# Hybrid streaming encoder layer: weight chunks of the last FFN tile placed in freed memory, its products spread over eight banks

**Profiler page.** The page is one execution under the profiler, slowest core; times in us unless marked ns, Lnnn a source line. Parts: engine busy times, 40 slices in busy tenths (PEclk is TensorE's granted clock), DMA queues, the critical chain, the costliest instruction groups (busy, mean ns, idle before and its releaser), DMA issues.

```text
span 1729.6 us, 34806 instructions; the slowest of 8 cores (1704.8 to 1729.6 us)
## 1 busy us (share of the span) xinstructions
PE 1350.0 (78%) x11635; PEld 1007.7 (58%) x11792; DVE 592.4 (34%) x1267; ACT 852.6 (49%) x1846; POOL 229.0 (13%) x253
## 2 busy tenths in 40 slices
PE   3567745687678868997998798979997898899865
PEld 1445633466456646674766576747674676657653
DVE  3324144225523362444244324342324224331211
ACT  3356543335353545464546555656565646566110
POOL 2112110220021003100300030003000210003020
PEclk9768967889899989998999999989999999999957
DMA  7989999464334424542444244314432343316655
GB/s 196 127 87 123 121 108 165 119 166 159 102 119 155 138 87 142 167 130 76 155 157 131 80 140 149 113 66 147 147 115 81 110 134 99 114 42 151 211 197 193
DMA packets 96410, 225.69 MB, mean 130 GB/s; under 512 B 40560, under 2 KB 47344, under 8 KB 95728
## 3 DMA queue, kind: packets, MB, share of 16 engines
q1 hardware_dynamic: 73904, 199.16, 36.6%
q0 software_dynamic: 22336, 24.30, 12.8%
HBM read 235.99 MB, written 28.52 MB: 153 GB/s over the span
## 4 chain that ended last, share of the span: by engine, by line
PE 55%; DMA 12%; issue 11%; DVE 9%; ACT 9%; SPq 1%; ACTq 0%; DVEq 0%; POOL 0%; POOLq 0%
PE bank L742 14%; PE bank L760 10%; PE bank L657 6%; PE bank L674 5%; PE bank L656 4%; DMA wr<-wff_bf 4%; PE bankM L581 3%; PE bankM L515 3%; DMA w_out_lru<-w_out 3%; ACT rl L1022 2%; DMA stg_in<-w_in 2%; PE bankM L579 2%; DVE xc L1145 2%; DMA x<-xp_all 1%; DVE ff_sb L1382 1%
## 5 line engine op out<-in xcount | busy, mean ns | idle before, releaser
L984 ACT ACTIVATE PT<-bank 128x512 bf16<-128x512 f32 x576 | 337.3, 596 | 278.2 <-PE bank L657 223.1
L742 PE MATMUL bank<-xn2T,wr 128*128 128x256 bf16 (+1 forms) x2304 | 283.2, 282 | 60.0 <-ACT rl L1022 39.6
L760 PE MATMUL bank<-wr,hid 128*128 128x256 bf16 x2176 | 285.0, 278 | 36.6 <-DMA wr<-wff_bf 15.5
L742 PEld LDWEIGHTS bank<-xn2T,wr 128*128 128x128 bf16 x2304 | 223.3, 104 | 98.8 <-issue 72.9
L674 PEld LDWEIGHTS bank<-V,PT 128*128 128x128 bf16 x2176 | 173.3, 101 | 153.5 <-issue 44.4
L760 PEld LDWEIGHTS bank<-wr,hid 128*128 128x128 bf16 x2176 | 207.0, 100 | 74.8 <-issue 47.1
L674 PE MATMUL bank<-V,PT 128*128 128x129 bf16 x2176 | 219.3, 226 | 23.2 <-DVE oln L1251 21.7
L657 PE MATMUL bank<-qrT,krT 128*128 128x512 bf16 x544 | 214.4, 394 | 17.0 <-ACT PT L984 5.1
L1464 POOL TENSOR_TENSOR hid<-rl 128x512 bf16<-128x512 f32 (+1 forms) x144 | 147.7, 1026 | 426.7 <-ACT rl L1022 426.5
L1022 ACT ACTIVATE rl<-bank 128x512 f32<-128x512 f32 (+1 forms) x144 | 82.6, 573 | 228.8 <-PE bank L742 228.8
L656 PE MATMUL bank<-qlatT,KT 128*128 128x512 bf16 x395 | 156.4, 396 | 30.4 <-ACT PT L984 26.9
(11 more groups left out here) (177 smaller groups left out, 1814.4 us busy)
## 6 DMA issues: line engine op xcount, KB each, us to landing
wr<-wff_bf SPq DMA_DIRECT2D x288, 512.0 KB, 3.8
x_in<-xp_all SPq DMA_DIRECT2D x33, 512.0 KB, 3.8
wff_bf<-w_ffn POOLq DMA_DIRECT2D x16, 1024.0 KB, 16.2
x<-xp_all SPq DMA_DIRECT2D x16, 512.0 KB, 4.5
y_own<-ff_sb SPq DMA_DIRECT2D x16, 512.0 KB, 2.8
stg_in<-w_in SPq DMA_DIRECT2D x8, 720.0 KB, 5.4
V<-cckv POOLq DMA_DIRECT2D x16, 256.0 KB, 7.5
ckv_p<-kv_f SPq DMA_DIRECT2D x33, 64.0 KB, 1.6
```

The lines of the kernel that those rows point to most:

```text
L742: ins = pe.matmul(bank[F][:, f2 * n:(f2 + 1) * n], t.wr[c % 3][:, ch, f2 * 128:(f2 + 1) * 128], t.xn2T[:, ch, 0:n], start=ch == 0, stop=ch ...
L760: ins = pe.matmul(bank[F][:, tt * 256:(tt + 1) * 256], t.hid[:, fc, tt * 128:(tt + 1) * 128], t.wr[c % 3][:, fc % 8, :], start=fc == 0 and ...
L984: act.activation(t.PT[u % 3][:, 0:n], src, AF.Exp, scale=ATTN_SCALE).then_inc(s["s_P"], 1)
```

**Old kernel.**

| what | value |
|---|---|
| time, median of 3 runs | 1722.92 us (1718.07 to 1806.28) |
| profiled execution, its own time | 1731.35 us |
| profiled execution, span of the slowest core | 1729.6 us (cores 1704.8 to 1729.6) |
| PE busy / ACT / DVE / POOL | 78% / 49% / 34% / 13% |
| loads `wr<-wff_bf` | 288 of 512 KB, median 3.8 us from issue to landing |
| tile 7, down half, first wait for its weights | from 1592.6 us |
| tile 7, last down matmul ends | 1638.2 us |
| tile 8, first matmul | 1639.5 us |
| tile 8, last down matmul ends | 1721.1 us |

**Task.**

```python
# one layer, D_MODEL = 1024, D_FF = 4096, BATCH = 4, SEQ = 4096, 32 running streams with 32 frames
xn = rms_norm(x, g_pre_mix)
x_lru, gate, c_q, c_kv, k_r = jnp.split(xn @ w_in, ...)
y_lru = rglru(causal_conv(x_lru)) * jax.nn.gelu(gate)      # recurrence
o_mla = chunk-causal latent attention over 8 heads, key rank 128 + 32
mix = jnp.concatenate([y_lru, o_mla], axis=-1) @ w_out
x = x + rms_norm(mix, g_post_mix)
hid = jax.nn.relu(rms_norm(x, g_pre_mlp) @ w_up)
ff = jnp.square(hid) @ w_down
x = x + rms_norm(ff, g_post_mlp)
```

**Patch.** Tile 8 (`LAST`) no longer takes all its weights through the ring. Its chunks 0 to 21 go to 22 places `wt` that overlie memory of other streams: 10 in weights and buffers of the front end, 4 in the recurrence's, 8 in the attention's keys, values and queries. The first 10 are loaded between the steps of the last recurrence, the other 12 between the steps of the last `mix`. Chunks 22 to 24 use the ring, chunks 25 to 31 reload the places of chunks 0 to 6 once those up steps are over. The up products of tile 8 go round four banks and each down quarter has a bank of its own, the relu results alternate between the halves of `rl`, and the last `mix` is placed in the first 0.7 of the down half of tile 7 instead of 0.9.

```diff
 NDN = 35
+NFRONT, NRECUR, NATTN = 10, 4, 8
+NTAIL = NFRONT + NRECUR + NATTN
+LAST = 8
+UP_BANKS = (0, 6, 7, 4)
+DOWN_BANKS = (5, 1, 2, 3)
...
                 ff(i, (p - 1) // 2)
-    for tok, i in order(("m", 0, NMIX, 0.0, 0.9), ("w", NUP, NDN, 0.0, 1.0)):
+    for tok, i in order(("m", 0, NMIX, 0.0, 0.7), ("w", NUP, NDN, 0.0, 1.0)):
         mix(i, NOWN) if tok == "m" else ff(i, 7)
...
     return 2 if k < 8 else 1
+def chunk_place(c):
+    n = c - 32 * LAST
+    if n < 0:
+        return c % 3, c // 3, True
+    if n < NTAIL:
+        return n, 0, False
+    if n < NTAIL + 3:
+        return (c - NTAIL) % 3, (c - NTAIL) // 3, True
+    return n - NTAIL - 3, 1, False
...
+    t.front_off = [sb_ptr[0] + 4096 * n for n in range(5)]
     t.w_in_bf = sb("w_in_bf", [128, 8, NIN], BF16)
...
     t.W_comb = sb("W_comb", [128, 8, D], BF16)
+    t.front_off.append(sb_ptr[0])
     t.W_ql = sb("W_ql", [128, 2, 8, 128], BF16)
...
+    t.attn_off = [sb_ptr[0] + 4096 * n for n in range(6)]
     t.KT = sb("KT", [128, NX * 128], BF16)
...
+    t.front_off += [sb_ptr[0] + 4096 * n for n in range(4)]
     t.x_in = [sb(f"x_in{i}", [128, D], F32) for i in range(2)]
...
     t.xl_p = sb("xl_p", [128, 4, 3 + 256], F32)
+    t.lru_off = [sb_ptr[0]]
     t.xc = sb("xc", [128, 4, 256], F32)
...
     t.qr_s = nc.alloc_sbuf_tensor_at("qr_s", [128, 8, 32], F32, offset=tr_off + 1024)
+    t.lru_off += [tr_off, sb_ptr[0], sb_ptr[0] + 4096]
     t.t_i = sb("t_i", [128, 4, 256], F32)
...
     t.y_lruT = [sb(f"y_lruT{i}", [128, 4, 128], BF16) for i in range(2)]
+    t.attn_off += [sb_ptr[0], sb_ptr[0] + 4096]
     t.qlatT = [sb(f"qlatT{i}", [128, 8, 128], BF16) for i in range(2)]
...
+    t.wt = [nc.alloc_sbuf_tensor_at(f"wt{n}", [128, 8, 256], BF16, offset=off)
+            for n, off in enumerate(t.front_off + t.lru_off + t.attn_off)]
+    assert len(t.wt) == NTAIL
     t.bank = [nc.alloc_psum_tensor(f"bank{i}", [128, 512], F32) for i in range(4)]
...
 ]
+SEMS += [f"d_wt{n}" for n in range(NTAIL)]
...
+    def chunk(c):
+        pl, turn, ring = chunk_place(c)
+        pe.wait_ge(s[f"d_wr{pl}" if ring else f"d_wt{pl}"], 16 * (turn + 1))
+    def chunk_tile(c):
+        pl, _, ring = chunk_place(c)
+        return t.wr[pl] if ring else t.wt[pl]
     def ff(i, k):
...
             c = 32 * k + i
+            out = bank[UP_BANKS[i % 4] if k == LAST else F]
             if i == 0:
...
                     pe.wait_ge(s["s_prodc_dve"], 8)
-            else:
+            elif k < LAST:
                 pe.wait_ge(s["s_rl"], 16 * k + i)
-            pe.wait_ge(s[f"d_wr{c % 3}"], 16 * (c // 3 + 1))
+            elif i >= 4:
+                pe.wait_ge(s["s_rl"], 16 * k + i - 3)
+            chunk(c)
+            w = chunk_tile(c)
             for f2 in range(2):
                 for ch in range(8):
-                    ins = pe.matmul(bank[F][:, f2 * n:(f2 + 1) * n], t.wr[c % 3][:, ch, f2 * 128:(f2 + 1) * 128], t.xn2T[:, ch, 0:n],
+                    ins = pe.matmul(out[:, f2 * n:(f2 + 1) * n], w[:, ch, f2 * 128:(f2 + 1) * 128], t.xn2T[:, ch, 0:n],
                                     start=ch == 0, stop=ch == 7)
...
             dq, sub = down_step(i)
-            j = 4 * dq + sub // 2
-            c = 32 * k + NUP + j
-            if sub == 0:
+            c = 32 * k + NUP + 4 * dq + sub // 2
+            out = bank[DOWN_BANKS[dq] if k == LAST else F]
+            if sub == 0 and k < LAST:
                 pe.wait_ge(s["s_rl"], 16 * k + 16)
...
             if sub % 2 == 0:
-                pe.wait_ge(s[f"d_wr{c % 3}"], 16 * (c // 3 + 1))
+                chunk(c)
             if dq == 0:
                 pe.wait_ge(s["s_hid"], 16 * k + 2 * sub + 2)
+            w = chunk_tile(c)
             for fl in range(4):
...
                 for tt in range(nb):
-                    ins = pe.matmul(bank[F][:, tt * 256:(tt + 1) * 256], t.hid[:, fc, tt * 128:(tt + 1) * 128], t.wr[c % 3][:, fc % 8, :],
+                    ins = pe.matmul(out[:, tt * 256:(tt + 1) * 256], t.hid[:, fc, tt * 128:(tt + 1) * 128], w[:, fc % 8, :],
                                     start=fc == 0 and tt == 0, stop=fc == 31 and tt == nb - 1)
...
             act.wait_ge(s["s_up"], 16 * k + i + 1)
-            act.wait_ge(s["s_hid"], 16 * k + i)
-            act.activation(t.rl[:, 0:2 * n], bank[F][:, 0:2 * n], AF.Relu).then_inc(s["s_rl"], 1)
+            if k < LAST:
+                act.wait_ge(s["s_hid"], 16 * k + i)
+                act.activation(t.rl[:, 0:2 * n], bank[F][:, 0:2 * n], AF.Relu).then_inc(s["s_rl"], 1)
+            else:
+                act.wait_ge(s["s_hid"], 16 * k + max(0, i - 1))
+                act.activation(t.rl[:, i % 2 * 256:i % 2 * 256 + 256], bank[UP_BANKS[i % 4]][:, 0:256], AF.Relu).then_inc(s["s_rl"], 1)
         elif i < NUP + 32:
...
                 dve.tensor_copy(t.ff_sb[:, 0:nb, dq * 256:(dq + 1) * 256],
-                                bank[F][:, 0:256 * nb].rearrange("p (t d) -> p t d", t=nb)).then_inc(s["s_ffcp"], 1)
+                                bank[DOWN_BANKS[dq] if k == LAST else F][:, 0:256 * nb].rearrange("p (t d) -> p t d", t=nb)).then_inc(s["s_ffcp"], 1)
         elif i == NUP + 32:
...
                 pool.wait_ge(s["s_wd"], 16 * k)
-            r = t.rl[:, 0:2 * n].rearrange("p (f t) -> p f t", f=2)
+            r0 = 256 * (i % 2) if k == LAST else 0
+            r = t.rl[:, r0:r0 + 2 * n].rearrange("p (f t) -> p f t", f=2)
             pool.tensor_tensor(t.hid[:, 2 * i:2 * i + 2, 0:n], r, r, ALU.mult).then_inc(s["s_hid"], 1)
...
                 sp.wait_ge(s["s_wd"], 16 * k + j - NUP + 1)
-        sp.dma_start(out=t.wr[c % 3][:].rearrange("p c n -> p (c n)"), in_=t.wff_bf[c % 32]).then_inc(s[f"d_wr{c % 3}"], 16)
+        src = c % 32 if c < 32 * LAST else NTAIL + c - 32 * LAST
+        sp.dma_start(out=t.wr[c % 3][:].rearrange("p c n -> p (c n)"), in_=t.wff_bf[src]).then_inc(s[f"d_wr{c % 3}"], 16)
+    def tail_load(n):
+        if n == 0:
+            sp.wait_ge(s["s_gmm"], NOWN + 1)
+        elif n == NFRONT:
+            sp.wait_ge(s["s_y"], NOWN + 1)
+        elif n == NFRONT + NRECUR:
+            sp.wait_ge(s["s_PV"], UBASE[NOWN])
+        elif n >= NTAIL + 3:
+            sp.wait_ge(s["s_up"], 16 * LAST + n - NTAIL - 2)
+        pl = n % (NTAIL + 3)
+        sp.dma_start(out=t.wt[pl][:].rearrange("p c n -> p (c n)"), in_=t.wff_bf[n]).then_inc(s[f"d_wt{pl}"], 16)
...
     def lru(k, q):
+        if q == NOWN - 1 and 2 <= k < 2 + NFRONT:
+            tail_load(k - 2)
         if k == 16 and q == SAMPLE:
...
                 w_load(c)
+        elif j == NOWN and k < 13:
+            tail_load(NFRONT + k - 1)
...
         nb = tile_blocks(k)
-        if i < NUP:
+        if i < NUP and k < LAST:
             w_load(32 * k + i + 3)
-        elif i < NUP + 32:
+        elif i < 32 - NTAIL - 3:
+            tail_load(NTAIL + 3 + i)
+        elif NUP <= i < NUP + 32 and k < LAST:
             dq, sub = down_step(i)
-            c = 32 * k + NUP + 4 * dq + sub // 2 + 3
-            if sub % 2 and c < 32 * 9:
-                w_load(c)
+            if sub % 2:
+                w_load(32 * k + NUP + 4 * dq + sub // 2 + 3)
         elif i == NUP + 34:
...
```

**Estimate beforehand.** The prediction took one TensorE chain, tile 8 with nothing beside it (81.6 us), to bound the kernel's end. Tile 8 saves 43 us, early loads cost 1, late loads 10: -32 us, so 1691 us, between 1675 and 1710 us.

**After the run.** The edit saved 2.6% of the run time.

The changed kernel takes 1679.60 us (median), against 1722.92 us before. The ratio is 0.9742, with a 95% interval from 0.9711 to 0.9774: 2.6% faster, about 44 us. The profiled execution after took 1677.04 us, with a span of 1675.5 us on its slowest core, core 5 (the cores take 1656.7 to 1675.5 us). Both medians are of five executions (for the kernel before too, where the table says 3), and the ratio leaves out the two slow ones of each kernel, which is why the range of the kernel before reaches 1806.28 us.

What follows compares the result with a forecast made beforehand.

Steps and rivals of the forecast that it cites:

- two waits leave one chain: In tile 8, four banks take the relu off TensorE's chain and 22 chunks in place take the loads off.
- the clock returns: In tile 8, if PE is dense: up steps at 1.05 us instead of 1.87 us at half clock.
- within 2%: Outcome for the whole kernel: time within 2% of the kernel before, chance 0.51.
- faster by over 2%: Outcome for the whole kernel: more than 2% faster than the kernel before, chance 0.44.
- Tile 8: Last stretch of TensorE before norm and store: about 39 us instead of 81.6 us, 43 us less.
- 5 us of half clock: Allowance within the 39 us of tile 8 for TensorE running at half clock: 5 us.
- 2 us for evictions: Allowance within the 39 us of tile 8 for evictions: 2 us.
- the products themselves: In tile 8: up half 16 x 1.05 = 17 us, down half 128 matmuls at 0.119 us, 15 us.
- 16.1 us of idle time: Up half of tile 8 before: PE idles 16.1 of 35 us for the relu and a weight load.
- The first 10 chunks: Loaded in period 15, where the DMA rings idle for a time (1 GB/s): 1 us lost.
- The 12 chunks beside the last mix: Loads in the down half of tile 7: about 2.2 us a chunk, tile 7 ends near 1649 us, 10 us given back.
- The feared way to slower: Late loads starve tile 7 for 30 us, half clock through tile 8, ring loads 15 us behind: 1738 us; slower, chance 0.05.

**Why the prediction was right, and which terms were off.**

**The cause.** The kernel became 44 us faster because tile 8, the last FFN tile, which runs on TensorE with nothing beside it, fell from 82.8 to 30.5 us (means of eight cores). Two things happened there together: TensorE no longer waits for the relu or for weights, and its clock stayed at 2.4 GHz (granted clock 1.00) where it had been at 1.2 GHz (0.50) in most of the up half and 0.7 to 0.8 in the down half. The 52 us divide into 30 us of idle time (31.6 us before, 1.4 us after) and 22 us of products that run faster (51.2 us busy before, 29.1 us after). About 7 us are given back in tile 7, whose down half took 51.9 us instead of 45.0 us beside 12 of the moved loads.

**Neither part is worth much alone.** With the eight banks alone tile 8 took 6.6 us less, and the kernel was 0.4% faster. With the weights in freed memory alone it took 20.4 us less, and the kernel was 0.7% faster.

| tile 8, mean of eight cores | us | TensorE busy, us | idle, us | clock, up half | clock, down half |
|---|---|---|---|---|---|
| kernel before | 82.8 | 51.2 | 31.6 | 0.53 | 0.76 |
| banks alone | 76.2 | 43.0 | 33.2 | 0.76 | 0.81 |
| places alone | 62.4 | 45.1 | 17.2 | 0.54 | 0.90 |
| both | 30.5 | 29.1 | 1.4 | 1.00 | 1.00 |

Added up the two parts give 27 us of tile 8, where both together took off 52.3 us. So 25 us come only when both waits are gone. With banks alone the up half could take a chunk of weights about every 1 us, and the ring of three can't bring them: the relu wait turned into a wait for weights, the idle time did not fall, and all of the gain is from a clock that came back in part. With the weights in place alone, the gap of 0.79 us after each step kept the clock at 0.50 in 14 or 15 of the 16 up steps, with no weight to wait for. The up half took 42.8 us so, and 16.1 us with both parts. Of these 27 us, 12 us are the clock (TensorE is busy 28.7 us there, and 16 separate steps at full clock would take 16.8 us, an estimate from 1.05 us a step), 2 us are saved because steps that follow each other at once overlap (14.9 us busy), and nearly all of the rest is the relu wait itself, 13.2 us against 1.3 us.

**The clock fell with the gaps and came back without them.** In the kernel before, with twelve useless products after each up step of tile 8 and all waits kept, the granted clock went back to 1.00 within two steps of a long wait, and the up half fell from 49.2 to 42.4 us, although TensorE did more. This bears out a sentence of the Trainium skill ("TensorE: Matmul & The Clock Gate", section "What's actually happening"): "the default state is throttled, and activity releases the throttle". The waits need not be long: with the weights in place and one bank, the slowest core's granted clock was 0.50 through 15 steps that each came after a wait, the first of 2.10 us and the others of 0.79 us.

**The terms of the sum, one by one.** The prediction was 1691 us with a range of 1675 to 1710 us; 1679.60 us lies in it, and its mechanism was right: two waits leave one chain, the clock returns, and moved bytes cost something where they go. The sizes were off. Its chances put "within 2%" a little ahead of "faster by over 2%", and the measured 2.6% is on the side that it held less likely.
- Tile 8 was put at 39 us, a saving of 43 us. It was 30.5 us, a saving of 52 us. This is the term that was mis-sized. It allowed 5 us of half clock, and there was none: in the last 2 us of tile 7 the clock was full on all eight cores, and the waits behind it (1.6 us at most, on one core) did not lower it. It allowed 2 us for evictions, which the four banks of the down half hide: TensorE waited 0.3 us there. It put the products themselves at 32 us, 1.05 us for an up step and 0.119 us for a down product, read where each group of 16 was timed by itself; back to back they took 29.1 us.
- The prediction's picture of the waits came from stretches cut too short: it read 16.1 us of idle time in 35 us of the up half, but the first of these waits, 6.65 us, lies almost wholly before that stretch. Over the whole up half TensorE idled 20.5 of 49.2 us, as the mean of eight cores. The sum did not use this reading.
- The first 10 chunks, loaded beside the last recurrence, were to cost 1 us. The up half of tile 7 grew by 0.2 us: no cost.
- The 12 chunks beside the last mix were to cost 10 us. The down half of tile 7 grew by 6.8 us, and with those loads left out it went back to 44.0 us, so the cause was named rightly. The working had three slips, which offset each other in part, so that the near hit owes something to luck. A chunk was put at 2.2 us from a stage that moved 223 GB/s, where the ring of three held the DMA back; at that rate 512 KB (524,288 bytes) take 2.35 us, and with more loads outstanding the rings moved about 300 GB/s at a share of 0.9, which is 1.75 us. It counted 25 loads, and SyncE issued 28 in this stage, 16 of the ring and the 12 new ones. And 25 loads of 2.2 us from 1592 us end at 1647 us, not 1649 us. 28 loads of 1.75 us make 49 of the 51.9 us that the stage took. The Trainium skill ("DMA: Bandwidth & Descriptors", section "Specifications") gives about 358 GB/s as the HBM limit of one core. The means over the stage, 285 to 315 GB/s on the eight cores, stay below it, but the measured rate of core 2 was 377 GB/s in one stretch of 20 us, above that figure (packets are counted in the stretch in which they start).

```profile
1607.00:1627.00 20.00, 14.09 (x111) 10.85 (x112) 3.27 (x4) 2.42 (x10) 0.00 (x0) 0.91 1.01 377
```

- Terms: -43 + 1 + 10 = -32 us predicted; -52 + 0 + 7 = -45 us measured in the stages, -44 us by the ratio.

The prediction named 1680 us as the time with hardly any contention. That the kernel came out there is chance: the contention was real, 7 us, and tile 8 gave the rest.

**The feared way to slower** was that the late loads starve tile 7 for 30 us and the clock stays at half through tile 8. It did not come: the late loads did lengthen tile 7, by 7 us and not 30, and although TensorE waited 11.9 us for weights there on the slowest core, its clock was 0.90 in that stage (0.96 as the mean of eight cores) and full at its end. (The time given for it, 1738 us, does not follow from its own terms: 30 us more in tile 7, 60 us for tile 8 instead of 81.6 us, and 15 us for loads that fall behind make about 1746 us.)

**What to carry to other kernels.**

Price a serial stretch of TensorE at full clock with no waits, and then ask for each wait whether its removal leaves another one that keeps the engine from being dense: one part of such a change alone may show a fraction of what both give. Bytes moved out of that stretch are paid for where they go; take the price of a load under pressure from a stage with many loads outstanding, as a shallow ring shows its own depth: about 200 to 223 GB/s here with three chunks, and 300 GB/s with more outstanding.

**What was not expected of the hardware.**

- Useless products can pay: 192 of them (14.0 us busy on core 2) made the kernel before 0.5% faster (ratio 0.9953, 0.9928 to 0.9978).
- The clock can stay at half in a steady state: with the weights in place and one bank, 15 steps in a row of 1.86 us work ran at half clock on the slowest core, 14 of them after a gap of 0.79 us. At full clock such a step would have taken 1.05 + 0.79 = 1.84 us (an estimate from the two rows) instead of 2.65 us.
- GpSimd's square of 128x256, 0.61 us in most of the up half before, took up to 1.60 us in the changed kernel while VectorE finished tile 7 (chain of work that ended last, core 5). That is where the first small waits of tile 8 come from, 1.3 us in all. In the kernel before, too, the first two squares of tile 8 took 1.34 and 1.56 us (core 2). Whether the two engines disturb each other was not tried.

```profile
1643.20 0.93 issue
1644.12 1.60 POOL hid L1517
1645.81 0.39 ACT rl L1074
1646.20 0.24 issue
```
